# Conv channel mean in stage 3: four tiles added on GpSimd, one product with ones, later in the order

### What is the reference?

```python
def _layernorm(x, g, b):
    xf = x.astype(jnp.float32)
    xc = xf - jnp.mean(xf, axis=-1, keepdims=True)
    y = xc * lax.rsqrt(jnp.mean(xc * xc, axis=-1, keepdims=True) + EPS)
    return (y * g.astype(jnp.float32) + b.astype(jnp.float32)).astype(x.dtype)
...
    u = jax.nn.silu(_layernorm(u, conv_ln_g, conv_ln_b))
    out = jnp.einsum('btc,cd->btd', jnp.concatenate([o, u], axis=-1), w_out)
...
def step(s, inp):
    d, u = inp
    return d[..., None] * s + u, s
...
x = x + gt1 * mix
h = _rmsnorm(x, norm_ffn_g) * (1.0 + sc2) + sh2
logits = jnp.einsum('btd,de->bte', h, w_router).astype(jnp.float32)
```

### Which lines change?

GpSimd adds the four conv tiles of each latent block into the region `sq` (three adds of 128x512), and TensorE multiplies that sum by ones once. The context block keeps its four products. On TensorE the mean moves behind the head 0 products and the first third of the next tile's projection; the head 1 products move behind the rest of it. On VectorE the residual of tile g0 moves ahead of the centring, and the add of head 1 behind the reciprocal of tile g0.

```diff
--- before.py
+++ after.py
@@ -391,6 +391,7 @@
         r_x2st, r_h2st = [sem("r_x2st0"), sem("r_x2st1")], [sem("r_h2st0"), sem("r_h2st1")]
 
         P_AFF, P_COPY = 5, 7
+        r_cs = Sig(s_cst, 0, 0, 20)
 
         def upto(eng, sig_, n):
 
@@ -1456,6 +1457,15 @@
                                    cat_hl[:, 0, 4 * half:4 * half + 4, 128 * t:128 * t + 128].bitcast(f32),
                                    ALU.subtract).then_inc(r_lo.sem, 1)
 
+            def conv_sum(m):
+                pool.wait_ge(r_c, 16 * (m + 1))
+                pool.wait_ge(r_st, 2 * m)
+                tot = part("sq", m, 0)
+                for ct in range(1, 4):
+                    pool.tensor_tensor(tot, cat_f(m)[:, 4, :] if ct == 1 else tot, cat_f(m)[:, 4 + ct, :],
+                                       ALU.add).then_inc(r_cs.sem, 1)
+                    upto(pool, r_cs, 3 * (m - 1) + ct)
+
             p, first, final = Blk(), Blk(0), Blk(NBLK - 1)
             lo_tile(p, 0)
             pool.wait_ge(s_mu.sem, 16)
@@ -1513,6 +1523,8 @@
                 if NT3[m] == 4:
                     cat_lo(m, 3, 0)
                     cat_lo(m, 3, 1)
+                if m < NBLK:
+                    conv_sum(m + 1)
                 if m == 1:
                     routing_constants()
             stage_end(pool, 2)
@@ -1910,6 +1922,10 @@
             def conv_mean(m):
                 pe.wait_ge(r_c, 16 * (m + 1))
                 wait_pos(pe, r_cn, 4 * m)
+                if m > 0:
+                    upto(pe, r_cs, 3 * m)
+                    pe.matmul(psum[6][:, 0:T3[m]], ones[:, :], part("sq", m, 0), start=True, stop=True).then_inc(r_me, 1)
+                    return
                 for ct in range(4):
                     last = pe.matmul(psum[6][:, 0:T3[m]], ones[:, :], cat_f(m)[:, 4 + ct, :], start=(ct == 0),
                                      stop=(ct == 3))
@@ -2029,16 +2045,15 @@
                 if prep is None:
                     last_tiles(g0)
                     return
-                conv_mean(prep)
                 if m > 0:
                     router(g0 - 1)
                 inter(prep, (0,))
                 out_half(g0 + 1, 0, 0, 4)
-                inter(prep, (1,))
+                conv_mean(prep)
                 if m > 0:
                     router_sum(g0 - 1)
                 out_half(g0 + 1, 0, 4, KC)
-                inter(prep, (2, 3))
+                inter(prep, (1, 2, 3))
                 row_T(g0)
                 if NT3[m] == 2:
                     out_half(g0 + 1, 1, 0, 4)
@@ -2745,15 +2760,15 @@
                 if m > 1:
                     logit(g0 - 2)
                 back_states(prep, 5, NC3[prep])
+                if m > 0:
+                    logit_rows(g0 - 1)
+                add_inter(prep, (0,))
+                residual(g0)
                 centre(prep)
                 if m > 0:
-                    logit_rows(g0 - 1)
-                add_inter(prep, (0, 1))
-                if m > 0:
                     logit(g0 - 1)
-                residual(g0)
                 inverse(g0)
-                add_inter(prep, (2, 3))
+                add_inter(prep, (1, 2, 3))
                 gate_heads(prep)
                 if NT3[m] == 2:
                     stat_recips(prep)
```

### What does the profiler show before the change?

The page is one execution under the profiler, slowest core; times in us unless marked ns, Lnnn a source line. Parts: engine busy times, 40 slices in busy tenths (PEclk is TensorE's granted clock), DMA queues, the critical chain, the costliest instruction groups (busy, mean ns, idle before and its releaser), DMA issues.

```text
span 2400.0 us, 43832 instructions
## 1 busy us (share of the span) xinstructions
PE 2240.2 (93%) x16687; PEld 2053.6 (86%) x16687; DVE 1667.6 (69%) x2936; ACT 1193.9 (50%) x1935; POOL 721.8 (30%) x663
## 2 busy tenths in 40 slices
PE   4889999999996899975999999999999999999995
PEld 4778878788885677753999999999999999999995
DVE  2879979799788766767666655665656656666585
ACT  3765363553524454432545554555445554555574
POOL 2000000000001311101254455544554455544551
PEclk8999999999997999987999999999999999999998
DMA  8986677657747566355476677667776677666986
GB/s 297 347 292 217 219 245 248 238 184 273 221 131 265 166 203 198 102 178 139 151 206 193 184 199 214 188 183 200 198 214 183 176 213 198 207 184 185 299 253 241
DMA packets 289654, 505.79 MB, mean 211 GB/s; under 512 B 26178, under 2 KB 232895, under 8 KB 273921
## 3 DMA queue, kind: packets, MB, share of 16 engines
q1 hardware_dynamic: 249622, 376.39, 47.9%
q0 software_dynamic: 39424, 126.64, 19.5%
q10 hardware_dynamic: 490, 1.16, 0.1%
HBM read 405.61 MB, written 98.53 MB: 210 GB/s over the span
## 4 chain that ended last, share of the span: by engine, by line
PE 61%; DVE 5%; ACT 2%; issue 1%; DMA 1%; POOL 0%; SPq 0%; DVEq 0%; POOLq 0%; ACTq 0%
PE bank L1650 19%; PE bank L1652 19%; PE bank L1651 19%; PE bank L1904 1%; DVE work_exp L2921 1%; DVE work_proj L2560 1%; PE bank L1970 1%; PE bank L1914 1%; PE bank L1922 1%; DMA work_exp<-x_rows 0%; POOL cat_hl L1454 0%; PE bank L1979 0%; PE bank L2213 0%; DVE wo_hl L2711 0%; ACT hl_exp L1231 0%
## 5 line engine op out<-in xcount | busy, mean ns | idle before, releaser
L1650 PE MATMUL bank<-act_hl_exp,hl_exp 128*128 128x288 f32 x3072 | 909.2, 296 | 12.2 <-DVE hl_exp L3100 7.3
L1651 PE MATMUL bank<-act_hl_exp,hl_exp 128*128 128x288 f32 x3072 | 906.5, 295 | 0.0
L1652 PE MATMUL bank<-act_hl_exp,hl_exp 128*128 128x288 f32 x3072 | 905.0, 295 | 0.0
L1650 PEld LDWEIGHTS bank<-act_hl_exp,hl_exp 128*128 128x128 f32 x3072 | 576.7, 188 | 13.7 <-DVE hl_exp L3100 9.8
L1652 PEld LDWEIGHTS bank<-act_hl_exp,hl_exp 128*128 128x128 f32 x3072 | 578.6, 188 | 0.0
L1651 PEld LDWEIGHTS bank<-act_hl_exp,hl_exp 128*128 128x128 f32 x3072 | 577.3, 188 | 0.0
L3100 DVE TENSOR_TENSOR hl_exp<-work_exp,hl_exp 128x1024 fp32r<-128x1024 f32 x192 | 231.3, 1226 | 206.1 <-ACT hl_exp L1231 206.1
L3100 DVE TENSOR_TENSOR hl_exp<-raw_exp,hl_exp 128x1024 fp32r<-128x1024 f32 x192 | 232.0, 1225 | 193.3 <-ACT hl_exp L1231 193.3
L2560 DVE SCALAR_TENSOR_TENSOR work_proj<-work_proj,wcv 128x392 f32<-128x392 f32 (+12 forms) x600 | 338.8, 635 | 1.2
L1231 ACT ACTIVATE hl_exp<-work_exp 128x1024 fp32r<-128x1024 f32 x192 | 199.2, 1054 | 201.3 <-PE bank L1652 201.3
L1231 ACT ACTIVATE hl_exp<-raw_exp 128x1024 fp32r<-128x1024 f32 x192 | 198.5, 1052 | 161.5 <-PE bank L1652 161.5
(11 more groups left out here) (411 smaller groups left out, 3317.4 us busy)
## 6 DMA issues: line engine op xcount, KB each, us to landing
hl_proj<-park_w POOLq DMA_DIRECT2D x80, 1024.0 KB, 6.1
raw_exp<-in_w_e_gate_dram SPq DMA_DIRECT2D x32, 1024.0 KB, 5.9
raw_exp<-in_w_e_up_dram SPq DMA_DIRECT2D x32, 1024.0 KB, 5.8
work_exp<-in_w_e_gate_dram SPq DMA_DIRECT2D x32, 1024.0 KB
work_exp<-in_w_e_up_dram SPq DMA_DIRECT2D x32, 1024.0 KB, 6.5
raw_exp<-in_w_e_down_dram SPq DMA_DIRECT2D x32, 1024.0 KB, 6.2
work_exp<-in_w_e_down_dram SPq DMA_DIRECT2D x32, 1024.0 KB, 5.8
park_w<-hl_proj SPq DMA_DIRECT2D x8, 2048.0 KB, 12.0
```

What stands on the lines that cost most here:

```text
L1650: pe.matmul(out, lh, rh, start=first, stop=False)
L1651: pe.matmul(out, lh, rl, start=False, stop=False)
L1652: return pe.matmul(out, ll, rh, start=False, stop=last_)
```

### How long did it take before?

| what | value |
|---|---|
| median of 3 runs | 2403.95 us |
| profiled execution | 2401.75 us, span 2400.0 us |
| PE, DVE, ACT, POOL busy over the span | 93%, 69%, 50%, 30% |
| 840 to 900 us: PE, DVE, ACT, POOL busy of 60 us | 59.73, 37.95, 31.14, 10.21 us |
| 780 to 840 us: PE, DVE, ACT, POOL busy of 60 us | 52.59, 45.61, 28.06, 21.50 us |
| granted TensorE clock, 719-780, 780-840, 840-1020 us | 0.75, 0.94, 1.00 |

### What did the forecast say?

Stage 3 was taken as bound by TensorE in its steady blocks. Block losses of about 4, 4, 1.4 and 1.4 us plus about 1 us of lower clock gave 2404 + 11 = 2415 us; predicted 2414 us, range 2403 to 2421.

### Faster or slower?

The edit cost 0.7% of the run time.

The changed kernel takes 2416.94 us (median of 6 runs, 2414.75 to 2421.22); before, on the same occasions, 2399.93 us. The ratio is 1.007 with a 95% interval of 1.0055 to 1.0084: slower by 0.7%, about 17 us. The profiled execution took 2415.47 us, with a span of 2413.7 us, against 2400.0 us before.

The account below looks back on a forecast made before the run.

Parts of the forecast that it names:

- 4, 4, 1.4, 1.4 and 1: Stage 3: about +4 us each in blocks 1 and 2, +1.4 us each in blocks 3 and 4, about 1 us lower clock.
- The adds hold back the recurrence: VectorE's state recurrence: GpSimd's three adds delay the states by about 2.7 us, and the first GLA products wait.
- The moved mean: TensorE: of 3.6 us moved away only about 2 us can be won; 0.9 us of mean comes back later.
- The late centring: VectorE: centring precedes head 1's add, so head 3's products wait; 0.7 us lost in steady blocks, about 2 us in block 1.
- the lower clock: TensorE: about 1 us lost to a lower clock behind the new gaps.

### Why was the prediction right, and which terms were off?

The forecast was 2414 us (2403 to 2421), slower; measured were 2416.94 us against 2399.93 us before, a ratio of 1.007 (1.0055 to 1.0084). The main cause is that GpSimd's three adds per block run while VectorE computes the states that the next products wait for, and that the mean, which used to fill TensorE's wait there, has been moved away. With the adds started after the states, and nothing else altered, the kernel took 2401.1 us, a ratio to before of 0.9998 (0.9988 to 1.0008).

The direction and the main waits were right. That the two numbers lie 3 us apart is in part luck: the forecast added 10 us to a base of 2404 us (its own terms come to 11.8 us: 4, 4, 1.4, 1.4 and 1), while the change measured 17 us on a base of 2399.93 us.

**The adds hold back the recurrence.** Forecast: a step takes 1.2 us beside a GpSimd tensor operation for 0.29 us alone, three steps are hit, so 2.7 us a block. Measured: the recurrence took 13.49 us for 10.42 in block 1, and 2.84 to 3.28 us more in the other blocks. The total was sized well by two errors that cancel: four steps were hit, at 0.97 us each (3.87 us beside the three adds). With the adds left out (and the mean taken from one tile) it took 10.43 us again and the kernel 2403.37 us. VectorE's step has two tensor inputs in SBUF, and so has GpSimd's add. The Trainium skill, in "SBUF — State Buffer", section "Who interferes with whom", says: "A DVE instruction with two SBUF inputs contends with a GpSimd instruction that reads SBUF". The runs agree for the adds: beside the late ones, the residual's add of two SBUF tensors took 2.13 us for 1.23, and operations that read a PSUM bank and SBUF took 1.28 us as ever.

**The moved mean.** Forecast: only about 2 of the 3.6 us moved can be won, since the router then waits for ScalarE's copy and the products for the states, and 0.9 us comes back later. Measured with no adds and the changed order: the router waits 1.18 us for ScalarE, head 0's products of blocks 3 and 4 start 2.2 us earlier, and 1.1 us of that is left at the end of the block (64.1 us for 65.2). With no adds the changed order takes 9 us more than the old one (1.001 against 0.9972 of before). With the adds in the old order the kernel took 2405.23 us (1.0014, 1.0004 to 1.0025).

So neither cost alone is the measured 17 us: by the ratios it is 0.38% for the order and a further 0.6% for the adds, less the 0.28% that the single product brings. The order and the single product nearly cancel, and the kernel with both and no adds is level with before; the adds make the rest. In the old order the adds cost 0.42%. That they cost more in the changed order is what the traces show (15.4 us against 11.5 over the four blocks, one execution each), but the difference of the ratios is within their intervals. The single product brings 6.8 us, where the TensorE passes saved are 2.6 us a block, 10.4 us.

**The late centring.** Forecast: head 3's products lose about 2 us in block 1 and 0.7 us elsewhere. Measured: 1.91 us in block 1, and 0.37 to 0.38 us in the others, the same with no adds (1.89 and 0.37 to 0.38).

**Where it was off: the lower clock.** The forecast had "about 1 us of lower clock". The stretch from head 0's products to the mean took 5.51, 6.63 and 5.50 us in blocks 1, 2 and 4 at a granted clock of 0.66, 0.55 and 0.69, and 3.97 us in block 3 at 1.00: 5.7 us. By block the change cost 5.1, 6.1, 1.2 and 3.0 us (transposes 790.06 to 795.16, 839.85 to 851.02 and so on, each less the delay carried in), where 4, 4, 1.4 and 1.4 were forecast with the clock apart. Less the clock these are 3.6, 3.4, 1.2 and 1.5 us, so the waits were sized well and the clock was not.

**A wait that was not foreseen.** In block 4 the adds begin before a logit that stands in the middle of the recurrence, and TensorE's transposes wait 1.57 us for it. By itself this costs nothing: head 0's products start at 972.50, when the states are done (972.40), 55.1 us behind the transposes of the block before, and in block 3, without that wait, it was 54.9 us. But it splits the idle time in three (1.57, 1.17 and 0.65 us), and behind these the clock was 0.69 and 1.5 us were lost; in block 3 two gaps of the same sum (1.17 and 2.18 us) were followed by a clock of 1.00.

Stage 3 ends 15.3 us later (last transposes 1062.26 to 1077.57) and the span of the profiled execution is 13.7 us longer. Whether the 1.6 us between them come back in the stages behind is not shown: executions of the kernel before differ by 7 us (2397.47 to 2404.53), and the medians by the full 17 us.

### What carries over to other kernels?

Before work goes from a full engine to one that idles, read what runs beside it and what that pays: here 4 us of adds on GpSimd took 3 us from a VectorE recurrence on the critical path, while the same adds behind the recurrence took 0.9 us (block 1) from an add that nothing waited for. Work that fills a wait is not worth its duration when it leaves; the next two releases (ScalarE's copy, the states) set what can be won. And price a new gap on TensorE twice, once as idle time and once as the slower work behind it: 4.57 us of idle time was followed by a loss of 1.5 us, 1.18 and 4.83 us by 2.7 us, and some 3.4 us in two or three pieces by nothing once and by 1.5 us once.

### What did the runs show of the hardware that was not expected?

- Not every GpSimd operation slows the recurrence much. In the kernel before, 20 steps took 6.22 us with GpSimd busy for 4.53 of the 6.3 us around them, in masks and memsets (`affine_select` of up to 128x128 bf16, 0.5 us each); with GpSimd idle there (adds after the states) they took 5.93 us. Beside three adds (3.95 us) they took 9.06 us.
- The subtracts of 128x512 that make the low parts count one by one: the 32 steps of block 1 took 9.52 us when both were over before the first step (adds after the states), 10.42 us beside the second of them (kernel before) and 11.46 us beside both (no adds, old order).
- The granted clock fell unevenly for like gaps. In the changed kernel 1.17 and 2.18 us of idle time with the router between were followed by 1.00 (block 3), and 1.57, 1.17 and 0.65 us by 0.69 (block 4). With no adds and the changed order, the 32 products took 1.15 us after a gap of 1.70 us in block 1, and 1.97 us after 1.18 and 1.80 us in block 2. So the idle time just ahead does not settle it; what else does is not shown.
- Three adds took 3.95 to 4.01 us beside the recurrence and 4.17 to 4.18 us beside the residual. No run has them alone.
